# Encoder block on eight cores: the second sequence's row norm placed in the output projection of the first, and weight staging placed in the merge

## The diff under test

It does four things.

- The row norm of sequence b+1 is issued inside the output projection of sequence b, tile by tile, in buffers of its own (`xn`, four of float32; `hn`, two of bf16). The separate stage remains for the first sequence alone. SyncE loads four tiles at the start and each further one when its buffer has been read. ScalarE squares and takes the root ahead of the second norm's square, and it copies the transposed tile into `hT` at the end of a tile (VectorE did that before). All transposes of these tiles use bank `PB[0]`, each waiting until the one before has been copied.
- The router logits then have only `PB[1]`: each product waits until the bias was added to the last one.
- The tables of cosines and sines of both sequences are built at the start.
- The staging pieces of the second row norm (8) and of both output projections (6 and 6) are issued in the merge, which has groups of 5 in place of 3.

```diff
+    xn = [ar.alloc("xn%d" % i, [128, D], F32) for i in range(4)]
+    hn = [ar.alloc("hn%d" % i, [128, D], BF16) for i in range(2)]
...
 # TensorE, outproj
-                    if gt >= 2:
-                        e.wait_ge(s_lg, gt - 1)
-                    proj(PBF[gt % 2][:, 0:36], lambda k: h2T[gt % 2][:, k, :], lambda k: wr[:, k, :], 8).then_inc(s_lgm, 1)
+                    if gt >= 1:
+                        e.wait_ge(s_lg, gt)
+                    proj(PBF[1][:, 0:36], lambda k: h2T[gt % 2][:, k, :], lambda k: wr[:, k, :], 8).then_inc(s_lgm, 1)
+                if b + 1 < NSEQ and 1 <= t <= NT:
+                    n = (b + 1) * 18 + t - 1
+                    e.wait_ge(s_nh, n + 1)
+                    e.wait_ge(s_nT, n)
+                    for k in range(8):
+                        ins = e.transpose(out=PB[0][:, k, :], in_=hn[(t - 1) % 2][:, k * 128:(k + 1) * 128], identity=ident[:])
+                    ins.then_inc(s_ntr, 1)
...
 # ScalarE, outproj
+            def hT_copy(t):
+                n = (b + 1) * 18 + t
+                e.wait_ge(s_ntr, n + 1)
+                e.activation(out=hT[:, :, t * 128:(t + 1) * 128], in_=PB[0][:], func=AF.Copy).then_inc(s_nT, 1)
+
             for t in range(NT):
                 gt = b * NT + t
+                if b + 1 < NSEQ:
+                    norm_row(xn[t % 4], s_xt[t % 4], 16 * ((b + 1) * 4 + t // 4 + 1), (b + 1) * 18 + t, hn[t % 2])
...
                 if t >= 1:
                     cast(gt - 1)
+                    if b + 1 < NSEQ:
+                        hT_copy(t - 1)
...
 # VectorE, outproj, between the residual add and the second norm
+                    if b + 1 < NSEQ:
+                        norm_row(xn[t % 4], gmixB, (b + 1) * 18 + t, hn[t % 2])
...
 # VectorE, start
-            rope_tables(b)
...
             if b == 0:
+                for q in range(NSEQ):
+                    rope_tables(q)
...
 # GpSimd
-                stage(3)
+                stage(5)
...
-            stage(8 * b)
...
-            stage(6)
...
 # SyncE, outproj
+            def load_next(t):
+                if t >= 4:
+                    e.wait_ge(s_nh, (b + 1) * 18 + t - 3)
+                e.dma_start(out=xn[t % 4][:], in_=X[b + 1, t * 128:(t + 1) * 128, :]).then_inc(s_xt[t % 4], 16)
...
+                if b + 1 < NSEQ and t == 0:
+                    for r in range(4):
+                        load_next(r)
                 e.wait_ge(s_x1, 2 * gt + 2)
                 for h_ in range(2):
                     e.dma_start(out=OUT[h_][gt * 128:(gt + 1) * 128, :], in_=x1t[gt % 2][:, h_ * 512:(h_ + 1) * 512]).then_inc(s_x1s[gt % 2], 16)
+                if b + 1 < NSEQ and t + 4 < NT:
+                    load_next(t + 4)
```

More of the change, by code:

```diff
@@ L695, in tensor_program @@
             k = 1 + b * NSTAGE
-            for t in range(NT):
-                transpose_row(hb[t % 2], b * 18 + t)
+            if b == 0:
+                for t in range(NT):
+                    transpose_row(hb[t % 2], t)
             barrier(e, k + 1)
@@ L718, in norm_row @@
             sq = stat[:, n % 8:n % 8 + 1]
-            e.activation(out=hb[hs][:], in_=src[:], func=AF.Square, accum_out=sq).then_inc(s_nsq, 1)
+            e.activation(out=row[:], in_=src[:], func=AF.Square, accum_out=sq).then_inc(s_nsq, 1)
             e.wait_ge(s_nsq, n + 1)
@@ L923, in scalar_program @@
             k = 1 + b * NSTAGE
[L924 to L929, removed]
+            if b == 0:
+                for q in range(2 * NSEQ):
+                    e.wait_ge(s_ang, q + 1)
+                    dst = (sinT if q % 2 == 0 else cosT)[:, q // 2 * 48:(q // 2 + 1) * 48, :]
+                    e.activation(out=dst, in_=dst, func=AF.Sin).then_inc(s_sin, 1)
+                for t in range(NT):
+                    norm_row(xt[t % 4], s_xt[t % 4], 16 * (t // 4 + 1), t, hb[t % 2])
             barrier(e, k + 1)
@@ L950, in norm_row @@
             e.wait_ge(s_nrc, n + 1)
-            e.scalar_tensor_tensor(out=hb[hs][:], in0=src[:], scalar=sq, in1=gB[:], op0=ALU.mult, op1=ALU.mult).then_inc(s_nh, 1)
+            e.scalar_tensor_tensor(out=row[:], in0=src[:], scalar=sq, in1=gB[:], op0=ALU.mult, op1=ALU.mult).then_inc(s_nh, 1)
         def norm_T(n, out):
@@ L971, in rope_tables @@
                                  in1=invf[:].unsqueeze(1).to_broadcast([128, 48, 8]), op=ALU.mult))
-            for dst, shift in ((sinT, 0.0), (cosT, PI / 2)):
+            for whole, shift in ((sinT, 0.0), (cosT, PI / 2)):
+                dst = whole[:, b * 48:(b + 1) * 48, :]
                 step(e.tensor_scalar(out=angk[:], in0=ang[:], scalar1=shift, scalar2=1.0 / (2 * np.pi), op0=ALU.add, op1=ALU.mult))
@@ L975, in rope_tables @@
                 step(e.tensor_copy(out=angk[:], in_=angi[:]))
[L976 to L980, removed]
+                step(e.tensor_scalar(out=dst, in0=ang[:], scalar1=shift, scalar2=None, op0=ALU.add))
+                step(e.scalar_tensor_tensor(out=dst, in0=angk[:], scalar=-2 * np.pi, in1=dst, op0=ALU.mult, op1=ALU.add))
+                step(e.tensor_scalar(out=angk[:], in0=dst, scalar1=PI, scalar2=None, op0=ALU.is_gt))
+                step(e.scalar_tensor_tensor(out=dst, in0=angk[:], scalar=-2 * np.pi, in1=dst, op0=ALU.mult, op1=ALU.add))
+                e.tensor_scalar(out=dst, in0=dst, scalar1=-PI, scalar2=PI, op0=ALU.max, op1=ALU.min).then_inc(s_ang, 1)
         def attention(b):
@@ L1169, in logits @@
                 e.wait_ge(s_lgm, gt + 1)
-                e.tensor_tensor(out=lgA[:, gt, :], in0=PBF[gt % 2][:, 0:36], in1=biasB[:], op=ALU.add).then_inc(s_lg, 1)
+                e.tensor_tensor(out=lgA[:, gt, :], in0=PBF[1][:, 0:36], in1=biasB[:], op=ALU.add).then_inc(s_lg, 1)
             for t in range(NT + 2):
@@ L1541, in sync_program @@
             k = 1 + b * NSTAGE
[L1542 to L1548 removed]
+            if b == 0:
+                for t in range(NT):
+                    if t >= 4:
+                        e.wait_ge(s_nh, t - 3)
+                    e.dma_start(out=xt[t % 4][:], in_=X[0, t * 128:(t + 1) * 128, :]).then_inc(s_xt[t % 4], 16)
+                    if t == 3:
+                        e.dma_start(out=cst[:, 1024:], in_=CST[:, 1024:]).then_inc(s_cld, 16)
                 e.wait_ge(s_cld, 16)
```

34 lines of the change are left out of this document (15 added, 19 removed).

## The program it belongs to

```python
h = _rmsnorm(x, g_mix[l])
proj = h @ w_in[l]                      # attn q,k,v | conv x,B,C | mem q | gates
...                                     # three attention groups, conv branch, memory branch
merged = (gates[:, :, 0] * (o_attn @ w_proj_attn[l])
          + gates[:, :, 1] * (z_conv @ w_proj_conv[l])
          + gates[:, :, 2] * (o_mem @ w_proj_mem[l]))
x = x + merged @ w_out[l]
h2 = _rmsnorm(x, g_ffn[l])
x = x + _hierarchical_moe(h2, ...)      # 32 experts, top 2 within the best of 4 groups
```

## The kernel as it stood

| what | value |
|---|---|
| median of 3 runs | 2956.77 us (2955.68 to 2964.92) |
| the profiled execution's own time | 2951.4 us |
| its span, slowest core (core 2) | 2949.7 us |
| spans of the eight cores | 2897.5 to 2949.7 us |
| busy share of the span | TensorE 77%, weight load 40%, VectorE 44%, ScalarE 31%, GpSimd 23% |
| chain that ended last | TensorE 49%, DMA 18%, issue 12%, VectorE 11% |

### Its profile

How to read it: one execution, slowest core, us unless ns; L and a number is a source line. 1 busy time by engine, 2 the same in 40 slices (tenths; PEclk the granted TensorE clock), 3 DMA queues, 4 the chain that set the end, 5 groups by cost and what they waited for, 6 DMA issues and landing times.

```text
span 2949.7 us, 39917 instructions; the slowest of 8 cores (2897.5 to 2949.7 us)
## 1 busy us (share of the span) xinstructions
PE 2280.4 (77%) x12371; PEld 1182.3 (40%) x12564; DVE 1304.6 (44%) x2318; ACT 918.3 (31%) x1785; POOL 690.4 (23%) x725
## 2 busy tenths in 40 slices
PE   2778688899996647767898999794778678677774
PEld 1445344334434524444443444363433334333332
DVE  5667645434443556765544434367422122222221
ACT  3545633422222335545344222230112122111121
POOL 1120100011000011001010110001355566555564
PEclk9889889999997768888999999996988889888887
DMA  6999756247527679996363563452788988988887
GB/s 164 118 115 121 99 66 99 51 82 112 84 34 188 175 148 124 112 131 106 47 98 61 81 104 54 107 201 118 238 191 184 249 166 176 240 165 204 205 168 161
DMA packets 117787, 394.27 MB, mean 134 GB/s; under 512 B 23623, under 2 KB 24647, under 8 KB 112848
## 3 DMA queue, kind: packets, MB, share of 16 engines
q0 software_dynamic: 93408, 328.82, 62.3%
q1 hardware_dynamic: 24176, 62.89, 6.5%
HBM read 659.26 MB, written 175.64 MB: 283 GB/s over the span
## 4 chain that ended last, share of the span: by engine, by line
PE 49%; DMA 18%; issue 12%; DVE 11%; POOL 4%; ACT 3%; POOLq 2%; DVEq 0%; ACTq 0%; SPq 0%; another core or an unknown queue 0%
PE pf L388 36%; DMA out<-yt,rowi 11%; PE pb L388 6%; DMA wall<-wst,widx 4%; POOLq L373 2%; DMA xres<-x 2%; POOL out L1451 2%; POOL xg L1443 1%; PE pf L452 1%; DMA xt<-x 1%; DVE rp L1024 1%; PE pf L473 1%; DVE ycv L1089 1%; DVE hb L951 1%; PE pf L608 1%
## 5 line engine op out<-in xcount | busy, mean ns | idle before, releaser
L388 PE MATMUL pf<-wall,xgT 128*128 128x512 bf16 x1488 | 411.3, 421 | 206.0 <-DMA wall<-wst,widx 197.2
L1451 POOL DMA_INDIRECT out<-yt,rowi x190 | 303.9, 1599 | 288.9 <-DMA out<-yt,rowi 229.9
L388 PE MATMUL pf<-hT,wmg 128*128 128x512 bf16 x1504 | 344.2, 382 | 7.3 <-DVEq L373 5.2
L388 PEld LDWEIGHTS pf<-wall,xgT 128*128 128x128 bf16 x1520 | 154.1, 106 | 404.1 <-issue 292.5
L1304 DVE TENSOR_TENSOR actb<-pf,sa 128x512 bf16<-128x512 f32 x95 | 65.7, 692 | 552.2 <-PE pf L388 514.2
L865 ACT ACTIVATE sg<-pf 128x512 f32<-128x512 f32 x192 | 114.6, 597 | 413.3 <-PE pf L388 400.1
L388 PE MATMUL pf<-hT,wcv 128*128 128x512 bf16 x938 | 231.6, 399 | 6.5 <-DVE memT L955 3.0
L388 PEld LDWEIGHTS pf<-hT,wmg 128*128 128x128 bf16 x1536 | 151.1, 98 | 190.2 <-issue 11.7
L388 PE MATMUL pf<-wqkv,hT 128*128 128x512 bf16 x744 | 193.7, 420 | 28.7 <-POOLq L373 17.2
L899 ACT ACTIVATE sa<-pf 128x512 f32<-128x512 f32 x95 | 56.7, 597 | 433.5 <-PE pf L388 410.3
L388 PE MATMUL pf<-wall,actT 128*128 128x512 bf16 x728 | 173.4, 380 | 5.6 <-ACT actT L905 3.6
(11 more groups left out here) (227 smaller groups left out, 3686.9 us busy)
## 6 DMA issues: line engine op xcount, KB each, us to landing
wst<-w_exp POOLq DMA_DIRECT2D x192, 512.0 KB, 28.5
xt<-x SPq DMA_DIRECT2D x32, 512.0 KB, 5.2
xres<-x SPq DMA_DIRECT2D x32, 512.0 KB, 4.3
out<-x1t SPq DMA_DIRECT2D x64, 256.0 KB, 2.5
wmg<-w_mg POOLq DMA_DIRECT2D x32, 384.0 KB, 6.9
wqkv<-w_qkv POOLq DMA_DIRECT2D x18, 512.0 KB, 9.9
wcv<-w_cv POOLq DMA_DIRECT2D x24, 384.0 KB, 7.0
h2s<-h2b SPq DMA_DIRECT2D x32, 256.0 KB, 2.4
```

The lines of the kernel that those rows point to most:

```text
L388: ins = e.matmul(out, lhsT=lhs(k), rhs=rhs(k), start=k == 0, stop=k == nk - 1)
L1451: e.indirect_dma_start(out=OUT[h], out_offset=bass.IndirectOffsetOnAxis(ap=rowi[:, b:b + 1], axis=0), in_=yt[b % NY][:, h * 512:(h + 1) * ...
```

## Timing with the edit

Faster: a run takes 3.2% less time than it did.

The changed kernel takes 2871.57 us (median of 4 runs, the lowest 2864.33) where the kernel before takes 2957.74 in the runs beside it: a ratio of 0.9681 with a 95% interval of 0.9638 to 0.9723. By the medians that is 86 us less, by the ratio 94. A later repeat on another chip, with no edit, gave 0.9667 (0.9608 to 0.9726). Some runs were disturbed (one die or both at a lower clock, up to 3000 us and more), and all ratios and profiles here are of undisturbed runs but one profile, that of the repeat of the kernel before. The profiled execution took 2864.3 us, its span 2862.6 us on core 2, 87.1 us less than before. As a mean over the eight cores the spans went from 2927.8 to 2851.5 us, 76.3 less.

What follows compares the result with a forecast made beforehand. TensorE was taken to bound the merge, and a chain of loads and small steps the second row norm. Terms -71.3 + 8.9 - 17.8 - 11.6 = -91.8 gave 2859.6 us profiled, forecast 2865 us, range 2850 to 2892.

Steps and rivals of the forecast that it cites:

- Second row norm, -71.3: Between last logits' bias and second attention: the 72.8 us stage disappears, 1.5 us of barriers and first weight load stay.
- Tables, +8.9: Program start: the second table's serial chain of small VectorE steps delays the whole first row norm by 8.9 us.
- Pace, 6.48 us: First output projection: eight added transposes on a full TensorE lengthen each tile from 6.03 by 0.45 us.
- Start of the first output projection, 6 us: Uneven loads at that stage's start cost 6 us, bounds 1 and 17, where 31.6 were lost before.
- Waits for `xres` under 10 us: First output projection, a sign to check: VectorE's waits for the residual loads stay under 10 us in all.
- Rival 1: First output projection: row loads starve the residual, a tile takes 8.95 us, +37, 2902 us in all; chance 0.12.
- Second output projection, -11.6: Second sequence: with its six staging pieces gone, 1.5 of 13.1 us lost remain; bounds 9.4 to 13.1.
- Rival 3: Second output projection: its loss comes from the stores, not the staging; +11.6, 2877 us in all; chance 0.04.
- Merges, 0: Both merges: two more pieces a chunk at 4.5 us fit into the spare DMA time, so no time is added.
- Rival 4: Merges: weights come late behind the pieces; breaks even at 7.0 us a piece, 2986 us at 7.5; chance 0.02.
- Rival 5: First output projection: the moved norm stays in series, 7.1 us a tile, +9, 2874 us in all; chance 0.07.
- The bound on attention: Second sequence's attention: a change of its 297 us by more than 3 would show the prediction wrong.

Runs made afterwards that it cites:

- the late table: Against the changed kernel: the second sequence's table of cosines and sines is built behind the first row norm; 2854.41 us, 0.9663 of the kernel before.
- the doubled transposes: Against the changed kernel: the eight moved transposes of a tile are issued twice into the same bank; 2876.35 us, no ratio.
- the weights near the end: Against the changed kernel: GpSimd's load of the next attention weights is held until the 14th residual add; 2870.51 us, 0.9669 of the kernel before.
- the group of eight: Against the changed kernel: eight staging pieces a group in the merges, 14 in place of 32 in the attention; 2984.94 us, 1.0059 of the kernel before.
- the group of six: Against the changed kernel: six staging pieces a group in the merges, 26 in place of 32 in the attention; 0.9679 of the kernel before.

## Afterwards

### Why the prediction was right, point by point

2865 us were forecast, 2871.6 measured; the profiled execution was forecast at 2859.6 and took 2864.3. The direction, the size and most terms were right, and two steps missed: the start of the first output projection, and the room in the merges. Part of the closeness is luck. On core 2 the misses were +6.4 in the first output projection, +6.4 in the experts, -5.5 in the second attention and -1.7 in the second output projection, and they partly cancel.

- **Second row norm, -71.3.** Right: 1.2 us stand where 1.5 were kept. But the term hides where its length came from. Of its 73 us some 21 came from staging pieces, issued in it or in the stage before; with the pieces elsewhere it is 51, and moving the norm is then worth 12 us on core 2, more by the other counts, and not 71. The prediction's sum is right, as both parts were made together.
- **Tables, +8.9.** Right: +9.0 on core 2, +9.4 as a mean of the cores, and the late table took it back.
- **Pace, 6.48 us.** Right to the hundredth, for the reason given, as the doubled transposes show. VectorE's scale fell into the hole of 1.84 us, of which 0.38 was left.
- **Start of the first output projection, 6 us.** Missed: 12.6, inside the bounds of 1 to 17. The value was taken "nearer the low end, since the six staging pieces [...] are gone". The three pieces of `wqkv` that stayed were enough: `xn` and `xres` took 12.9 and 13.5 us to land, close to the high end of the step's landing range. The run with the weights near the end shows their part. Without them the start lost 2.3 us, so 10 of the 12.6 are the weights beside five `xn`. The term was mis-sized, and this is nearly all of the 6.4 us by which the stage was off. The estimate of 2 us by the fit of the Trainium skill ("DMA: Bandwidth & Descriptors", Anatomy of one DMA) was farther off. That fit is of a single DMA issued by GpSimd, and here it was put on eight loads at once, most of them SyncE's. What the Trainium skill says on the same page under Issuing engines are not separate DMA queues agrees with the trace: behind the weights that GpSimd issued VectorE waited for SyncE's loads: 8.0 us in the change, 9.95 with the weights behind the fifth tile and 8.1 behind the fourteenth.
- **Waits for `xres` under 10 us:** 8.0. Rival 1 didn't come: at even pace the loads kept up at a DMA share of 0.87.
- **Second output projection, -11.6.** -13.3: nothing of the loss stayed, where 1.5 us were kept. Rival 3 falls.
- **Merges, 0.** The time was right, the room was not. The price of 4.5 us a piece held in the two full stretches of the group of eight. But the working added the new pieces to the mean share of a merge whose queue had gaps, 16 us a chunk, in which the chunk's own weights came out too cheap. By the full queue's rate five pieces and the weights are 5 x 4.5 + 10 = 32.5 us (an estimate from the stretches of the group of eight), not 25. The share was to be "near 0.6" (the working's own 12 pieces of 4.5 us would have made it 0.67), and was 0.79. "The cover is 9 us a chunk" was wrong: it was about 2, and six of the eight chunks run at 0.92 to 1.02, as these two of them and the last two show (core 2):

```profile
602.00:636.00 34.00, 33.57 (x141) 13.88 (x145) 10.56 (x16) 8.45 (x13) 4.76 (x9) 0.94 1.00 124
636.00:670.00 34.00, 33.74 (x152) 14.35 (x154) 14.20 (x21) 7.16 (x12) 4.78 (x9) 1.00 0.92 105
...
807.00:842.00 35.00, 34.74 (x157) 14.79 (x159) 15.10 (x22) 7.53 (x13) 1.82 (x4) 1.00 0.46 60
842.00:876.00 34.00, 31.18 (x140) 12.96 (x140) 13.92 (x21) 6.80 (x12) 0.00 (x0) 1.00 0.00 0
```

  The weights of a chunk still landed in time at five, as the issues of 600 to 876 us show against the 10.4 us of the earlier trace rows:

```profile
wmg<-w_mg POOLq DMA_DIRECT2D x7, 320.0 KB, 10.2
```

  What was left was less than one piece a chunk, as the group of six shows: that the merges didn't grow at five is in part luck. Rival 4's condition, a piece at 7.0 us, did not come. But the chunk of 44.8 us at which it breaks even is nearly the 46 us of the group of eight, and that kernel's ratio is 1.0059.
- **Rival 5** (the norm in series, 7.1 us a tile) fell: the pace was 6.48.
- **Not foreseen:** -5.5 us in the second attention and branches, +6.4 in the experts. The bound on attention that was to show a fault, 3 us, was just passed on core 2 (294.7 against 297.75). As a mean over the eight cores the second attention with its branches took 516.0 us before and 516.9 after; core 2's 526.0 before was the longest of all. So nothing changed there. The experts' 6 us stay open, as said above.

### What to carry to other kernels

When a stage that is to be moved shares its time with background transfers, first ask how long it would be without them: here most of the gain was the transfers' and could be had alone. A stage bound by TensorE is a good place for them, but its room is to be counted chunk by chunk and at the rate of a full queue, the stage's own loads included, and not from a mean share; then test it with one piece more. A burst of 1.5 MB of weights cost under 1 us on core 2 beside the residual loads and stores alone, and a stall of 8 to 10 us at each of three places once the `xn` loads ran beside them. So before such a burst is moved, look for the load that is issued right behind it.

### What the runs showed of the hardware

- A staging piece, which reads float32 and writes 0.5 MB of bf16, cost 4.5 us of the 16 engines in an attention stretch, and 4.5 in the merge where the queue never ran empty (115 to 117 GB/s at a share of 0.99 to 1.01).
- The DMA share is no sum of prices: the same 18 pieces and weights made a merge's share 0.47 in one kernel and 0.57 in another, and the engines moved 81 GB/s at 0.50 but 105 at 0.92.
- A row tile of 0.5 MB took 3.9 us to land beside stores only, 13.5 beside other row loads and 1.5 MB of weights, and 34.2 beside row loads and 14 pieces (medians). What GpSimd had issued ahead held up SyncE's loads: without the weights the start of the stage lost 2.3 us in place of 12.6.
- The routing and experts' stage, which no kernel here touches, took 942 to 953 us as a mean over the cores in different profiles. A difference of 6 us there between two profiles says nothing.
